# Head 0's permutation product behind keys and values, two casts by ScalarE, projection bank order, and a finer last tile

## What was changed

Three places are touched.

- At the start of attention, for the first position tile, qp is planned behind kn and vh, and the casts of kn and vh out of PSUM are done by ScalarE and no longer by VectorE. In the second tile kn is planned one attention block later, which puts qp ahead of it. Waits on kn and vh ask the engine that read them.
- At the output projection the ring "mb" begins again with bank 0.
- In the last position tile of the final norm the squares of chunks 4 to 7 are taken one by one and the column sums are planned earlier. The last of four stores (two chunks each) is split in two.

```diff
+    def restart(self, name):
+        self.rings[name][1] = 0
...
-    for i, p in enumerate(first_pieces(0)):
+    for i, p in enumerate([(kind, 0, 0) for kind in ("qx", "qn", "kn", "vh")]):
         put(p)
         fill(lat, i)
-    put(*lat[5])
+    put(("qp", 0, 0), *lat[4] + lat[5])
     put(("blank", 1))
     first = {}
-    for tt, slots in ((1, (0, 0, 1, 1, 4)), (2, (6, 7, 13, 8, 15)), (3, (17, 18, 25, 20, 27))):
+    for tt, slots in ((1, (0, 0, 2, 1, 4)), (2, (6, 7, 13, 8, 15)), (3, (17, 18, 25, 20, 27))):
...
+    bk.restart("mb")
     proj_stage("w_o", "n3")
     ffn(1, False, opened(("n3", 3)))
-    for tt in range(NTT):
+    for tt in range(3):
         out_tiles("down1", tt, ("n4", tt), closing(("n4", tt - 1), 8) if tt else ())
         if tt:
             put(("store", tt - 1))
-    for some in opened(("n4", 3)):
-        put(*some)
+    last, beside = ("n4", 3), closing(("n4", 2), 8)
+    for oc in range(8):
+        put(("oc", "down1", oc, 3))
+        fill(beside, oc)
+        if oc in (3, 5):
+            put(("sq", last, oc - 3, 2))
+        if oc == 5:
+            put(("sqm", last, 0, 2))
+        if oc == 6:
+            put(("sq", last, 4, 1), ("sq", last, 5, 1), ("sqm", last, 2, 2))
+    put(("sq", last, 6, 1), ("sqm", last, 4, 1), ("sqm", last, 5, 1))
+    put(("store", 2))
+    put(("sq", last, 7, 1), ("sqm", last, 6, 1), ("sqm", last, 7, 1), ("fin", last), *scales(last))
     put(("last store",))
...
-                    pe.wait_ge(*dve_done.at(("read", ("kn", hd, kb // 4))))
+                    pe.wait_ge(*drained(("kn", hd, kb // 4)))
...
-                    pe.wait_ge(*dve_done.at(("read", ("vh", hd, kb // 4))))
+                    pe.wait_ge(*drained(("vh", hd, kb // 4)))
...
+                elif kind == "kn" and st[1:] == (0, 0):
+                    act.wait_ge(*pe_done.at(st))
+                    q.copy(out=HB(0, 1, 0, TT), in_=bank(st)).then_inc(*act_done.up(("read", st)))
+                elif kind == "vh" and st[1:] == (0, 0):
+                    act.wait_ge(*pe_done.at(st))
+                    q.copy(out=values(0)[:, 0:4, 0:128], in_=bank(st).rearrange("p (b n) -> p b n", b=4)).then_inc(
+                        *act_done.up(("read", st)))
...
-                elif kind == "kn":
+                elif kind == "kn" and st[1:] != (0, 0):
                     evict(st, HB(st[1], 1, st[2] * TT, TT))
...
-                elif kind == "vh":
+                elif kind == "vh" and st[1:] != (0, 0):
...
-                    for c in (1, 3, 5, 7):
-                        sp.wait_ge(*dve_done.at(("sc", ("n4", 3), c)))
-                        q.dma_start(out=out_d[3, :, (c - 1) * TT:(c + 1) * TT], in_=H(c - 1, 3, 2)).then_inc(
-                            *out_done.up((3, c), 16))
+                    for c, n in ((0, 2), (2, 2), (4, 2), (6, 1), (7, 1)):
+                        sp.wait_ge(*dve_done.at(("sc", ("n4", 3), c + n - 1)))
+                        q.dma_start(out=out_d[3, :, c * TT:(c + n) * TT], in_=H(c, 3, n)).then_inc(
+                            *out_done.up((3, c + n - 1), 16))
```

## The program it belongs to

```python
h = x
h = h + short_conv_mixer(rms_norm(h, attn_norm[0]), sc_w_in, sc_conv_w, sc_w_out)
h = h + conv_ffn(rms_norm(h, ffn_norm[0]), w_up[0], conv_w[0], conv_b[0], w_down[0])
hn = rms_norm(h, kv_in_norm)
c_kv = rms_norm(hn @ w_dkv, kv_latent_norm)       # 256 wide, norm "lk"
k_rope = rope(hn @ w_kr, positions)               # one for all heads
k_nope, v = c_kv @ w_uk, c_kv @ w_uv              # products kn and vh
c_q = rms_norm(rms_norm(h, attn_norm[1]) @ w_dq, q_latent_norm)   # 384 wide, norm "lq"
q = c_q @ w_uq                                    # products qn (plain) and qx, qp (rotary)
p = softmax(mask((q_nope @ k_nope.T + rope(q_rope) @ k_rope.T) * scale))
h = h + (p @ v) @ w_o
h = h + conv_ffn(rms_norm(h, ffn_norm[1]), w_up[1], conv_w[1], conv_b[1], w_down[1])
return rms_norm(h, final_norm)                    # norm "n4"
```

## Baseline

| what | value |
|---|---|
| median of 3 runs | 1579.42 us (1579.21 to 1581.54) |
| profiled execution, its own time | 1578.35 us |
| span of its slowest core | 1576.8 us (all cores 1569.4 to 1576.8) |
| TensorE matmuls busy | 1528.8 us, 97% of the span |
| VectorE busy | 1097.8 us, 70% |
| ScalarE busy | 561.7 us, 36% |
| TensorE's share of the chain that ended last | 94% |
| TensorE's waits in the attention start and at the projection | 3.2, 2.6, 1.5, 1.1, 1.0 and 0.7 us in total by line |

### Its profile

The page is one execution under the profiler, slowest core; times in us unless marked ns, Lnnn a source line. Parts: engine busy times, 40 slices in busy tenths (PEclk is TensorE's granted clock), DMA queues, the critical chain, the costliest instruction groups (busy, mean ns, idle before and its releaser), DMA issues.

```text
span 1576.8 us, 23640 instructions; the slowest of 8 cores (1569.4 to 1576.8 us)
## 1 busy us (share of the span) xinstructions
PE 1528.8 (97%) x8088; PEld 735.1 (47%) x8088; DVE 1097.8 (70%) x1875; ACT 561.7 (36%) x1009; POOL 85.8 (5%) x117
## 2 busy tenths in 40 slices
PE   5899999999999999999899999999999999999996
PEld 1344444444444444444356666644444444444442
DVE  3686657877778997776666555336877777777777
ACT  3221124322222222255556666743422222222243
POOL 0000000030300000000000000100000000000000
PEclk9999999999999999999999999999999999999998
DMA  9721312331313121201111111430421312131105
GB/s 197 156 41 21 60 41 36 59 74 27 54 27 61 34 51 24 41 1 35 37 19 27 21 21 21 61 61 12 71 40 27 54 19 50 27 54 27 28 1 213
DMA packets 47460, 76.10 MB, mean 48 GB/s; under 512 B 19504, under 2 KB 21296, under 8 KB 46320
## 3 DMA queue, kind: packets, MB, share of 16 engines
q0 software_dynamic: 25600, 47.45, 19.1%
q1 hardware_dynamic: 21744, 27.14, 6.0%
HBM read 107.61 MB, written 8.39 MB: 74 GB/s over the span
## 4 chain that ended last, share of the span: by engine, by line
PE 94%; DMA 3%; DVE 2%; issue 1%; ACT 0%; DVEq 0%; SPq 0%; ACTq 0%; POOLq 0%
PE ps L636 39%; PE ps L651 19%; PE ps L610 10%; PE ps L627 7%; PE ps L738 4%; PE ps L720 4%; PE ps L722 4%; PE ps L666 3%; PE ps L599 2%; PE ps L687 2%; DMA sb_W<-w_in 1%; DMA sb_h<-xT 1%; PE ps L705 1%; PE ps L695 1%; DVE sb_h L869 1%
## 5 line engine op out<-in xcount | busy, mean ns | idle before, releaser
L636 PE MATMUL ps<-sb_A,sb_W 128*128 128x512 bf16 x2816 | 629.7, 379 | 0.0
L636 PEld LDWEIGHTS ps<-sb_A,sb_W 128*128 128x128 bf16 x2816 | 275.5, 98 | 332.3
L651 PE MATMUL ps<-sb_B,sb_W 128*128 128x512 bf16 x1408 | 329.5, 379 | 0.0
L851 DVE TENSOR_TENSOR sb_h<-ps,sb_h 128x512 f32<-128x512 f32 x384 | 259.9, 687 | 70.1 <-PE ps L627 49.0
L793 ACT ACTIVATE sb_E<-sb_E,sb_cst 128x512 f32<-128x512 f32 x176 | 127.1, 722 | 323.5 <-DVE sb_E L925 323.5
L651 PEld LDWEIGHTS ps<-sb_B,sb_W 128*128 128x128 bf16 x1408 | 137.7, 98 | 166.1
L786 ACT COPY sb_Dg<-ps 128x512 f32<-128x512 f32 x176 | 103.1, 586 | 271.7 <-PE ps L636 267.6
L919 DVE TENSOR_SCALAR sb_E<-sb_Dg,sb_cst 128x512 f32<-128x512 f32 x176 | 86.3, 490 | 145.5 <-ACT sb_Dg L786 145.1
L610 PE MATMUL ps<-sb_A,sb_W 128*128 128x512 bf16 x768 | 172.2, 385 | 10.8 <-DMA sb_W<-w_in 10.6
L925 DVE SCALAR_TENSOR_TENSOR sb_E<-sb_Dg,sb_cst,sb_E 128x512 f32<-128x512 f32 x176 | 132.7, 754 | 18.4
L922 DVE SCALAR_TENSOR_TENSOR sb_E<-sb_Dg,sb_cst,sb_E 128x512 f32<-128x512 f32 x176 | 132.5, 753 | 18.4
(11 more groups left out here) (91 smaller groups left out, 1006.1 us busy)
## 6 DMA issues: line engine op xcount, KB each, us to landing
sb_W<-w_up POOLq DMA_DIRECT2D x44, 512.0 KB, 5.4
sb_W<-w_down POOLq DMA_DIRECT2D x10, 1024.0 KB, 11.1
sb_W<-w_in POOLq DMA_DIRECT2D x8, 768.0 KB, 8.5
sb_h<-xT SPq DMA_DIRECT2D x3, 2048.0 KB, 12.4
outT<-sb_h SPq DMA_DIRECT2D x3, 2048.0 KB, 6.3
sb_h<-xT SPq DMA_DIRECT2D x4, 512.0 KB, 9.0
sb_W<-w_out POOLq DMA_DIRECT2D x1, 2048.0 KB, 17.7
sb_W<-w_o POOLq DMA_DIRECT2D x8, 256.0 KB, 9.8
```

The source lines that it names most:

```text
L636: ins = q.matmul(bank(st), wv[:, k, half, :], As(k, tt), start=(k == 0), stop=(k == 7))
L651: ins = q.matmul(bank(st), dn_slot(gi)[:, j - GROUPS[gi][0], oc * 128:(oc + 1) * 128], ab(j, tt), start=((gi, j) == todo[0]), stop=((gi, j ...
L851: q.tensor_tensor(out=H(oc, tt), in0=bank(product), in1=H(oc, tt), op=ALU.add).then_inc(*dve_done.up(("read", product)))
```

## Forecast, written ahead of the run

TensorE was taken to bound the kernel almost everywhere, so only its idle places or the end count: 1.4 (attention start) + 1.5 (projection) + 1.0 (end) = 3.9 us, 4.1 with a small chance of the clock's gain: 1575.3 us, range 1573.3 to 1577.6.

## Timing with the edit

The kernel needs nearly the same time, 0.26% less.

The changed kernel takes 1576.29 us (median of 16 runs), the kernel before, run beside it, 1580.17 us. In some executions of either kernel the cores of one die or both run at a lower granted clock (0.87 to 0.95 in two of the changed kernel's 16) and the time is longer; the medians hold these too, the ratio leaves them out: 0.9974, 95% interval 0.9966 to 0.9982, which is 4.1 us faster, between 2.8 and 5.4.

A forecast was written before the change was run, and what follows sets the result against it.

The forecast's parts named there:

- The last tile: End of the final norm: 0.6 us from single-chunk squares plus 0.4 from the smaller last store, 1.0 us.
- VectorE sets the first scores: Attention start: TensorE waits for VectorE's unbroken PSUM reads; taking three casts out of the way brings scores earlier.
- that later score: Second tile's first score, at 788.61, waiting for that tile's rotary add: expected about 1.8 us earlier.
- that of the first score: Attention's first score, at 781.01, waiting for the rotary add: expected about 0.5 us earlier.
- The danger named: Attention start: ScalarE's casts delay both latent norms, lowered clock lasts some 8 us more, about 1582 us; slower 0.05.
- The key product costs its time again: Attention start: second tile's kn product moves from an idle stretch to busy time, about 0.4 us, so 1.4 stay.
- The bank: Output projection: TensorE idles 1.53 us for a bank the last attention output holds; starting at bank 0 saves 1.5 us.
- The lowered clock: Matmuls behind 788.61 take 0.58 for 0.38 us; less idling could spare 1 us or so; total raised 3.9 to 4.1.
- the smaller last store: End of the kernel: might give up to 0.6 us, counted as 0.4 because the tile before is being stored too.
- The first step: Final norm's last tile: one-chunk last square takes about 0.6, not 1.06 us, one column sum fewer; scaling 0.6 us earlier.

## Afterwards

### Why the prediction was right, and which of its terms were not

The forecast was 1575.3 us, 4.1 us less than the 1579.42 of before, within 1573.3 to 1577.6. Measured were 1576.29 us and a ratio of 0.9974, which is 4.1 us. The main cause, by the runs: 3.2 us come from two places where TensorE stood waiting, 1.65 us at the start of attention and 1.5 us at the output projection. On a core that pays nothing for a lowered clock (the lowest of the eight), the stretch from head 0's first query matmul to the projection took 261.2 us before, 259.7 with only the bank order changed, and 258.05 with the whole change. About 0.7 us more, by the two traces (0.85 with those of the other kernels taken in), come from stretches of lowered clock that fewer cores pay for. The last tile, forecast at 1.0 us, gave nothing.

- **VectorE sets the first scores: right.** With the casts of head 0's first keys and values put back on VectorE, the second tile's first score comes 14.25 us after the first query matmul, with them on ScalarE 13.26, before 15.00; the stretch up to the projection is 259.40 us against 258.05. With the casts on ScalarE and the old order it is 258.11 on a core that pays nothing for the clock. So the casts carry the gain in waiting, and the order only a small part of it: 0.3 us alone, under 0.1 beside the casts. What more the order gives lies in the clock (below). The forecast of that later score, 1.8 us earlier, was met with 1.74; that of the first score, 0.5, with 0.2 to 0.3. There the new order costs something: the permutation product, now behind the values and a norm's column sums, starts 5.62 us after the first query matmul and not 5.02 as before, and with the casts on ScalarE and the old order the first score comes at 6.80 us, not at 7.11 to 7.20.
- **The danger named did not come.** The forecast's way to a slower kernel was that ScalarE's casts would delay the latent norms and VectorE wait for them. In the trace of one core VectorE goes from the rotary add (779.33 us) to the scalings of the last latent norms (779.94 and 781.92) without waiting for ScalarE, and on to the second tile's queries at 783.60, 10.44 us after the first query matmul; before it was 11.43 us (785.04 and 773.61).
- **The key product costs its time again: right.** The forecast took 0.4 us off, for the second tile's key product, two matmuls that had filled an idle stretch. On a core that pays nothing for the clock in either trace the gain falls from 1.74 us at that score to 1.30 at the next. But a wait of TensorE ahead of the fourth tile's values later shrinks from 0.66 to 0.30 us, so that 1.66 us stay where 1.4 were forecast. It shrinks in the kernels with the casts on ScalarE and not in the one with the order alone. By which dependence was not traced.
- **The bank: right.** With the bank order as the only change the stretch up to the projection is 259.7 us, 1.5 less than before, and no other wait takes its place.
- **The lowered clock: right in kind, too small.** The forecast counted 0.2 us and held 1 us possible. Before, the eight cores' stretches up to the projection lie between 261.21 and 263.04 us. All eight have a stretch of lowered clock at the attention start; where it begins 5.4 to 7.6 us after the first query matmul it costs nothing (five cores), and where one begins 14.8 to 15.4 us after it, at the second tile's first scores, it costs 1.6 to 1.8 us (three cores). With the bank order alone, whose attention start is the old one, four cores of eight pay 1.5 to 1.9 us. In three kernels with the new start (the whole change, the one with the old last tile and the one with tile 2 stored early) three cores of 24 pay over 1 us. The mean above a core that pays nothing is 0.8 us over the 16 cores with the old start and 0.3 over the 24 with the new. The order seems to bring this, not the casts: with the casts back on VectorE that mean is 0.1 us, with the casts on ScalarE and the old order 0.7. These are single executions of eight cores each, and why was not traced. At the projection two cores of eight took 62.98 us before; in six kernels with the new bank order none of 48 took over 61.36. That is 0.4 us more in the mean. The granted clock (the third last figure) in the window at the projection shows it on one of those cores, here the kernel before:

```profile
1022.00:1046.00 24.00, 22.46 (x118) 10.64 (x116) 7.11 (x15) 7.68 (x15) 0.00 (x0) 0.93 0.19 26
```

and the same core and window after:

```profile
1022.00:1046.00 24.00, 23.97 (x129) 11.54 (x128) 8.43 (x17) 8.39 (x17) 0.00 (x0) 1.00 0.11 13
```

  TensorE is busy for 22.46 of 24 us before, with 1.5 us of waiting, and for 23.97 after, and the granted clock is 0.93 and 1.00. The Trainium skill (TensorE: Matmul & The Clock Gate, Part 1: The HAM clock gate) says that the throttled clock is the default and that activity releases it; the rows agree in that the slow stretches follow a wait and are gone from the projection when the wait is. When a given core falls is not settled: at the attention start one core of the changed kernel still paid 2.9 us, for waits hardly other than its neighbours'.
- **The last tile: wrong.** The forecast counted 0.6 us for squares taken one by one, since the scaling behind them followed unchanged, and 0.4 for the smaller last store, though "the tile before is being stored at the same time". The first step came true in itself: from the last square's start to the start of the factor's Exp it takes 2.08 us, before 3.02 on the median core. The failing step is to add it to the end. What ends the kernel is 4.2 MB of stores that begin when tile 2 is scaled, at the same point in both kernels, and from there to the end it takes 13.23 us in the mean of eight cores before and 13.23 after, on the slowest core of before at 317 and 307 GB/s with the DMA engines 86 to 88% busy. The 0.94 us came back as waiting: 5.84 us from the last scaling to the end on the median core, before 4.91. The 0.4 for the smaller last store was not there either. With tile 2 stored in four pieces as it was scaled, the same last stores landed in 3.2 us in place of 5.2 in the mean, the stretch was 3.66 us, and from the ConvFFN to the end it took 2.06 us less. With the last tile left as it was and the other two parts changed, the kernel took 0.9964 of the time before (0.9949 to 0.9980), no less of a gain than the whole change. The Trainium skill (DMA: Bandwidth & Descriptors, Specifications) gives about 358 GB/s as what a core can move to or from HBM. The trace agrees: over the whole window, landing included, the eight cores move 304 to 345 GB/s before and 308 to 355 after.

So the mechanism was right for the two waits and wrong for the last tile, and that the total met the forecast so closely was luck: a term of 1.0 us that was not there, against 0.3 us too little at the start and 0.5 to 0.65 too little for the clock.

### What to carry to other kernels

Before shortening a chain that ends in a store, ask how many bytes are queued ahead of that store when it is issued; if the queue is the limit, send the earlier bytes sooner instead. Where a fast engine waits for the last of a run of small jobs on another, count the run: each job moved to an idle engine is worth up to its spacing in the run (two casts 0.6 us apart brought the scores 0.8 to 1.0 us forward here). Reordering the fast engine's own work saved little waiting here, 0.3 us at most. An idle gap may cost more than its length, because the clock can fall behind it, so compare all cores by stretches and not the slowest core's span alone.

### What was not expected

- A TensorE gap of 1.5 us at the projection came with a low clock on two of eight cores, 1.69 us each, more than the gap itself.
- Where the low clock falls decides what it costs. In the windows of 32 us around the attention start three cores of the changed kernel show a granted clock of 0.95, and their attention stretch is the 258.05 us of the cores at 1.00: the slow products filled time in which TensorE would have waited. Its wait ahead of the second tile's permutation product is 0.12 to 0.21 us on these three and 1.80 on a core at 1.00.
- The last stores, of 256 KB, took 5.2 us to land behind a 2 MB store, in the mean of eight cores, and 3.2 us where that one had gone out earlier in four pieces.
